# The mask of the selected keys: from a TensorE product per unit to a GpSimd sum per unit

**Trace summary.** The page is one execution under the profiler, slowest core; times in us unless marked ns, Lnnn a source line. Parts: engine busy times, 40 slices in busy tenths (PEclk is TensorE's granted clock), DMA queues, the critical chain, the costliest instruction groups (busy, mean ns, idle before and its releaser), DMA issues.

```text
span 2034.7 us, 26583 instructions
## 1 busy us (share of the span) xinstructions
PE 1954.1 (96%) x9256; PEld 1572.8 (77%) x9264; DVE 1099.6 (54%) x1664; ACT 555.6 (27%) x1100; POOL 1210.1 (59%) x679
## 2 busy tenths in 40 slices
PE   7899999999998899998999999999999999999999
PEld 6776788888887777777788888877776678888887
DVE  6686479777786605554533443243986554333422
ACT  3126210000123316553312111132446532121110
POOL 6560578887764555666566666746560058666664
PEclk9999999999998899999999999999999989999999
DMA  7340167666541131114233223212220013232231
GB/s 264 118 165 1 62 228 267 237 238 218 194 156 62 61 93 42 42 52 162 67 102 103 93 93 101 95 52 94 74 82 1 1 62 114 93 103 93 93 102 64
DMA packets 62325, 221.14 MB, mean 109 GB/s; under 512 B 6907, under 2 KB 7163, under 8 KB 62124
## 3 DMA queue, kind: packets, MB, share of 16 engines
q1 hardware_dynamic: 45216, 161.71, 24.6%
q10 hardware_dynamic: 17036, 58.46, 8.0%
HBM read 218.00 MB, written 2.14 MB: 108 GB/s over the span
## 4 chain that ended last, share of the span: by engine, by line
PE 89%; DVE 5%; ACT 2%; issue 2%; POOL 1%; DMA 1%; ACTq 0%; SPq 0%; POOLq 0%; DVEq 0%
PE bank L303 25%; PE bank L304 24%; PE bank L305 24%; PE bank L801 2%; PE bank L333 1%; PE bank L338 1%; PE bank L419 1%; PE bank L334 1%; PE bank L624 1%; PE bank L760 1%; PE bank L636 1%; PE bank L811 1%; PE bank L649 1%; PE bank L1265 1%; PE bank L426 1%
## 5 line engine op out<-in xcount | busy, mean ns | idle before, releaser
L1122 POOL TENSOR_TENSOR w_lo<-raw,w_hi 128x1024 fp32r<-128x1024 f32 (+1 forms) x305 | 771.8, 2531 | 24.9
L303 PE MATMUL bank<-a_hi,w_hi 128*128 128x512 f32 x1960 | 766.7, 391 | 6.2 <-ACT probs_t L1354 2.2
L305 PE MATMUL bank<-a_hi,w_lo 128*128 128x512 f32 x1960 | 763.8, 390 | 0.0
L304 PE MATMUL bank<-a_lo,w_hi 128*128 128x512 f32 x1960 | 763.7, 390 | 0.0
L1117 POOL TENSOR_SCALAR w_hi<-raw 128x1024 fp32r<-128x1024 f32 x299 | 350.9, 1173 | 590.1 <-PE bank L305 372.2
L303 PEld LDWEIGHTS bank<-a_hi,w_hi 128*128 128x128 f32 x1960 | 368.8, 188 | 85.2 <-ACT probs_t L1354 2.6
L305 PEld LDWEIGHTS bank<-a_hi,w_lo 128*128 128x128 f32 x1960 | 368.6, 188 | 77.3
L304 PEld LDWEIGHTS bank<-a_lo,w_hi 128*128 128x128 f32 x1960 | 368.9, 188 | 75.7
L1652 DVE CUSTOM_DVE_ANT_0 y<-y,cond 128x1024 f32<-128x1024 f32 x96 | 221.7, 2343 | 4.8 <-DMA y<-in_ada 4.8
L1667 DVE SCALAR_TENSOR_TENSOR tmp<-bank,vecs,tmp 128x511 f32<-128x511 f32 x88 | 65.9, 749 | 260.7 <-ACT tmp L1372 260.7
L1372 ACT ACTIVATE tmp<-bank,vecs 128x512 f32<-128x512 f32 x88 | 68.4, 779 | 372.8 <-PE bank L305 364.9
(11 more groups left out here) (241 smaller groups left out, 2183.4 us busy)
## 6 DMA issues: line engine op xcount, KB each, us to landing
raw<-in_stream SPq DMA_DIRECT2D x299, 512.0 KB, 3.5
y<-in_ada ACTq DMA_DIRECT2D x96, 512.0 KB, 4.6
x<-in_x SPq DMA_DIRECT2D x4, 512.0 KB, 6.8
bias<-in_bias ACTq DMA_DIRECT2D x1, 2048.0 KB, 13.1
y<-rel_rows ACTq DMA_DIRECT2D x1, 2048.0 KB, 9.9
bias<-rel_rows ACTq DMA_DIRECT2D x1, 2048.0 KB, 20.2
out<-x SPq DMA_DIRECT2D x8, 256.0 KB, 2.0
cond<-in_c ACTq DMA_DIRECT2D x1, 512.0 KB, 7.4
```

The costliest lines, as they stand in the source:

```text
L303: pe.matmul(o, lhs_hi, rhs_hi, start=start, stop=False, **kw)
L304: pe.matmul(o, lhs_hi, rhs_lo, start=False, stop=False, **kw)
L305: return pe.matmul(o, lhs_lo, rhs_hi, start=False, stop=stop, **kw)
L1122: m = pool.tensor_tensor(w_lo[:, s, part], raw[:, j, part], f32(w_hi[:, s, part]), ALU.subtract)
```

**Timings so far.**

| what | value |
|---|---|
| median of 3 runs | 2033.06 us (2027.31 to 2034.32) |
| the profiled execution, its time and its span | 2036.45 us, 2034.7 us |
| PE busy over the span | 1954.1 us (96%) |
| DVE busy over the span | 1099.6 us (54%) |
| POOL busy over the span | 1210.1 us (59%) |
| first mask product to last transposes of the attention | 1519.9 to 1615.7 us |
| the chain's piece of line 624 that comes again with each eight units | at 1574.25, 1586.14, 1598.04 us (11.89 us apart) |

**Task.**

```python
_, sel = lax.top_k(isc, topk)
valid = sel <= t[None, :, None]
kg = k[bidx, sel]
vg = vals[bidx, sel]
logits = jnp.einsum('bqhd,bqkd->bqhk', qb, kg) * scale
bias = rel_bias[t5_bucket(t[None, :, None] - sel)]
logits = logits + jnp.swapaxes(bias, -1, -2).astype(jnp.float32)
logits = jnp.where(valid[:, :, None, :], logits, NEG_2)
p = jax.nn.softmax(logits, axis=-1)
return jnp.einsum('bqhk,bqkd->bqhd', p, vg)
```

**Change tried.** GpSimd forms table + `not_selected` in one of four buffers for each of the 48 units with i > 0, in the order of the units, and waits before the fifth and later ones until VectorE has used the buffer four such units back. VectorE reads that buffer in place of the head's table. TensorE's mask products and its wait for `selected` are gone. The fourth block of `out3` is split after the first four sums, and the blocks behind it after the last sum. The four buffers are tiles that nothing else uses in this stage.

```diff
+        masked_units = [(h, i) for h, i in d_units if i]
+        def prepared(h, i):
+            return masked_units.index((h, i))
+        def table_buf(n):
+            return (square_sum[:, 0, :], square_sum[:, 1, :], squares[:, 1, :], first_rows[:])[n % 4]
+        def d_table(h, cols):
+            return (y if h < 8 else bias)[:, h % 8, cols - 1::-1]
...
-                    masked = mask is not None and i
-                    m = pe.matmul(b[:, 0:cols], queries(h, i), keys(h, cols), start=True, stop=not masked)
-                    if masked:
-                        m = pe.matmul(b[:, 0:cols], ident_b[:], mask(i, cols), start=False, stop=True)
-                    m.then_inc(sems["scores"], 1)
+                    pe.matmul(b[:, 0:cols], queries(h, i), keys(h, cols), start=True, stop=True).then_inc(sems["scores"], 1)
...
-                    v.tensor_tensor_reduce(tmp[:, u % 4, 0:cols], (tmp[:, u % 4, :] if scaled else bank[u % 3])[:, 0:cols], tables(h, cols),
+                    table = tables(h, cols)
+                    if prepared is not None and i:
+                        v.wait_ge(table_ready, prepared(h, i) + 1)
+                        table = table_buf(prepared(h, i))[:, 0:cols]
+                    v.tensor_tensor_reduce(tmp[:, u % 4, 0:cols], (tmp[:, u % 4, :] if scaled else bank[u % 3])[:, 0:cols], table,
                                            -1.0, 3e38, ALU.add, ALU.min, neg_max[:, base + u:base + u + 1]).then_inc(sems["masked"], 1)
...
-            split_stream(begun, START["gu3"] + AHEAD)
+            split_stream(begun, START["out3"] + 3)
+            pool.wait_ge(q_scaled_late, TT)
+            pool.wait_ge(tables_landed, 32)
+            pool.wait_ge(selected, TT)
+            for n, (h, i) in enumerate(masked_units):
+                cols = P * (i + 1)
+                if n >= 4:
+                    pool.wait_ge(d_sems["masked"], d_units.index(masked_units[n - 4]) + 1)
+                pool.tensor_tensor(table_buf(n)[:, 0:cols], d_table(h, cols), not_selected[:, i, 0:cols], ALU.add).then_inc(table_ready, 1)
+                if n == 3:
+                    split_stream(START["out3"] + 3, START["out3"] + 4)
+            split_stream(START["out3"] + 4, START["gu3"] + AHEAD)
...
-            pe.wait_ge(selected, 4)
```

More of the change, by code:

```diff
@@ L247, in two_blocks @@
         onehot_landed = sem("onehot_landed")
-        masks_ready = sem("masks_ready")
+        masks_ready, table_ready = sem("masks_ready"), sem("table_ready")
         gain_landed, first_kept, first_spread, gated = sem("gain_landed"), sem("first_kept"), sem("first_spread"), sem("gated")
@@ L606, in act_pairs, with pe_attention @@
                     a.activation(big[:, c, :], bank[6 + c % 2][:], ACT.Copy).then_inc(sems["evac"], 1)
-        def pe_attention(pe, sems, units, queries, keys, values, probs, mask, evacuated, ready=()):
+        def pe_attention(pe, sems, units, queries, keys, values, probs, evacuated, ready=()):
             n = len(units)
@@ L651, in pe_attention, with dve_attention @@
                                 m.then_inc(sems["out"], 1)
-        def dve_attention(v, sems, units, tables, base, low=None, scaled=False):
+        def dve_attention(v, sems, units, tables, base, low=None, scaled=False, prepared=None):
             for step in range(len(units) + 5):
@@ L1342, in _ @@
                          lambda u: probs_t[:, u % 4, :],
-                         lambda i, cols: not_selected[:, i, 0:cols],
                          lambda c: low_done("dattn", c), ready=((q_placed, 14), (q_placed_late, 2)))
@@ L1963, in _ @@
             v.wait_ge(tables_landed, 32)
-            dve_attention(v, d_sems, d_units, lambda h, cols: (y if h < 8 else bias)[:, h % 8, cols - 1::-1], n_stat // 2,
+            dve_attention(v, d_sems, d_units, d_table, n_stat // 2, prepared=prepared,
                           low=lambda v, c: dve_low_of_bank(v, "dattn", c, bank[6 + c % 2]))
```

**Forecast.** DVE, at 12.4 us per eight units, was to pass PE's 10.4; with stalls not all overlapping, 13.7 us instead of 11.9 over eight groups gave 14 us more, so 2047 us, range 2034 to 2062.

**Effect.** Slower: a run takes 0.56% more time than it did.

Over seven runs of each kernel the changed kernel takes 2040.49 us (2039.23 to 2044.00) against 2029.78 us (2027.31 to 2034.32). The ratio is 1.0056, with a 95% interval of 1.0043 to 1.0068: about 11 us, or 0.6%, slower. The profiled execution took 2040.49 us, with a span of 2038.7 us.

The account below looks back on a forecast made before the run.

Parts of the forecast that it names:

- The direction and the mechanism: Steady attention: slower, as nearly every GpSimd sum stalls DVE's tmp-to-tmp multiply; slower by over 0.5% had chance 0.62.
- The mask products' worth: Attention, 48 units: removing PE's mask products saves 1 us per eight units, 8 us in all, most given back.
- The sums' length: GpSimd in the attention: six sums per eight units take about 4.8 us, from 1.01 us at 128x512.
- The stall: DVE's normalising multiply, held for almost each sum's whole length: about 4.4 us more per eight units.
- Nothing else moves.: Outside the steady turns: first tables ready before they are wanted, weight splits stay ahead, so no further change.
- The other side: Attention: sums fall where DVE waits for ACT's exponential, shorter PE chain gives 2027 us; faster by over 0.5% 0.08.

**Why the prediction came out right, and where its terms were off.**

**The main cause.** The kernel became about 11 us slower because each GpSimd sum, released by the end of a masking, starts just before VectorE's multiply from `tmp` to `tmp` and holds it until the sum is done. The 64 multiplies of the attention take 49.4 us instead of 24.7 us, and eight units 13.4 us instead of 11.9. With the sums left out, the multiplies were back at 24.7 us and the kernel at 2025.6 us; with all sums in place but read by nobody it took 2040.8 us, the changed kernel's 2040.5; with the same sums released one multiply later it took 2027.4 us.

The Trainium skill, "SBUF — State Buffer", section "SBUF: two separate sides", says that VectorE and GpSimd share a pair of ports that is "an **exclusive lock**, not a bandwidth split", and that VectorE needs it in its two-port mode or, beside a GpSimd operation that reads SBUF, with two inputs in SBUF. The traces agree: a multiply issued 0.03 us behind the start of a sum ended 0.15 us (256 columns) to 0.28 us (512 columns) behind the sum's end, and the masking, with one input in the bank, was not held (0.55 us at 384 columns, issued inside a sum or outside one).

**The direction and the time.** The forecast was 2047 us in a range of 2034 to 2062, 14 us above the 2033 us known then; measured were 2040.5 us, 10.7 us above a median of 2029.8 that more runs gave. The direction and the mechanism, argued from a cast that took 1.02 us inside a GpSimd operation and 0.43 us outside, were right. Of the 6.5 us between the forecast and the time, 3.3 us are the kernel before itself, whose median fell from 2033.1 to 2029.8 us with more runs. The chance of 0.62 was for slower by over 0.5%; the measured 0.56%, with an interval of 0.43% to 0.68%, lies on both sides of that line. Four terms were off.

**The mask products' worth.** They were put at 8 us, of which most would be given back. Removed alone they gave 0.48 us per eight units, 3.9 us in the stage, and 0.22% (about 4.5 us) in the time. The 0.22 us for which one of 512 columns holds TensorE was read rightly from the trace, and TensorE's work fell by 0.75 us per eight units (11.35 to 10.60), but a turn is a ring through three engines and only some two thirds of that shows.

**The sums' length.** The estimate took 4.8 us per eight units from an operation of 1.01 us at 512 columns. They took 1.16, 0.91 and 0.67 us at 512, 384 and 256 columns, 5.5 us per eight.

**The stall.** It was put at 4.4 us per eight units, and in the steady attention the multiplies grew by 3.2 us. One sum of 1.16 us in each turn ran while VectorE waited 1.01 us for ScalarE's exponential anyway, and held nothing. The others held the multiply for their length less about 0.23 us, since it is issued 0.03 us after the sum's start and ends 0.15 to 0.28 us behind its end, sooner than its own free time of 0.35 to 0.49 us: 0.93 us for 1.16, 0.67 for 0.91, 0.45 for 0.67. VectorE came to 11.0 us per eight, not 12.4, and so it isn't the limit by itself: the turn of 13.4 us is made of the held multiply, and the transposes and copies that wait for it. The forecast 13.7 us came close because a stall too large and a gain too large offset each other. By its own terms it let 2.8 of 4.4 us of stall show in the turn (13.7 less 10.9). No term led to that share, so it is luck that it was about right: the turn is 1.96 us longer with the sums than with the mask products and the sums both left out (13.37 and 11.41 us), of 3.2 us of stall.

**"Nothing else moves."** This step missed. The start of the attention grew by 2.8 us. The split of a weight block, now behind the first four sums, held the first multiply, which took 1.92 us in place of 0.29; in the kernel before, the split ended 0.9 us ahead of that multiply. TensorE stood idle for 2.63 us, and its granted clock was 0.50 of full, its lower level, in the next 3 us. The clock there is not the change's doing for certain: the kernel before had its lower stretch a few us earlier (0.65 and 0.78 over the two stretches of 3 us ahead of the attention), behind an idle stretch of 2.8 us that both kernels have. So the changed kernel was 1.5 us faster up to the first masking (5.54 us from the last scaling of the queries, in place of 7.08) and 4.4 us slower from there to the ninth (13.81 us in place of 9.45). With two shorter GpSimd operations in place of each sum, the second multiply was held by the split and took 1.99 us, TensorE stood idle for at most 1.46 us, its clock stayed at 1.00, and that second stretch took 10.80 us. The other 3.0 us thus lie with the lower clock and the longer sums together; how they divide was not settled.

**The other side.** The sentence that the time ends lower if the sums fall where VectorE waits for ScalarE named a real thing: one in six did so by itself, and with a later release most sums cost nothing, at 2027.4 us (2028.7 in 25 runs of the kernel before).

**What to carry to other kernels.**

Before giving work to GpSimd, look at what VectorE issues while it runs: here a multiply from SBUF to SBUF waited for the end of the GpSimd operation (1.16 us in place of 0.49), and an operation that reads PSUM did not (0.55 us either way). The event that releases the GpSimd work can be worth more than the work: one wait moved behind VectorE's multiply took 13 us off the changed kernel. Where such work can't be moved, shorter pieces can free VectorE earlier, even if they take longer in all: two operations of 0.62 us in place of one of 1.16 us took 8 us off. There the second piece waited for the first by a semaphore; pieces without such a wait were not run.

**What was not expected of the hardware.**

- Not every VectorE operation within SBUF is held. With the later release, a reciprocal of 128x1 (`rden` from `den`) was issued at 1562.52 us, inside a sum that ran from 1562.40 to 1563.56, and took its usual 0.16 us; the multiply of 256 columns behind it was held, 1.01 us instead of 0.35. That multiply grows by only 0.20 us from 128 to 512 columns (0.286 to 0.487 us), half of what the masking does (0.28 to 0.68 us). The Trainium skill, "VectorE: DVE Perf Modes", section "Mode 2×_2P — use both read ports for one tensor", says that an operation on one tensor, such as this multiply, can read it through both ports at two results per cycle, which fits the multiply's rate and its being held.
- Two GpSimd operations with one source, 0.08 us apart, let VectorE in between them: 35.5 us of multiplies, against 49.4 us with one two-source sum in the same place.
- TensorE's granted clock fell to 0.50 at the start of the attention in the changed kernel and in the one whose sums nobody read. In the kernel before, with the sums left out and with the later release it fell a few us earlier (to 0.65 to 0.69 over 3 us), behind an idle stretch of TensorE that both sets have. With two one-source operations in place of each sum it was 1.00 from 1501 us to the end of the attention, with the same idle stretch and a multiply held for 1.99 us. What decides between these isn't shown.
